# A hybrid encoder trunk on eight cores: gMLP mixing by 64-column stationary tiles, own orders for steps 0, 1 and 8, and another order of loads

### What does this kernel compute?

```python
for l in range(DEPTH):
    ada = cond @ w_ada[l] + b_ada[l]
    shift, scale, gate = jnp.split(ada, 3, axis=-1)
    h = _rms(x) * norm_gain[l]
    h = h * (1.0 + scale[:, None, :]) + shift[:, None, :]
    proj = h @ w_in[l]
    q, k, v, g_attn, u, v_gm, g_gm = jnp.split(proj, splits, axis=-1)
    attn = _windowed_gqa(...)      # 8 heads of 64, 2 kv heads, +-128 tokens, ALiBi, sink
    gm = _chunked_gmlp(u, v_gm, w_s[l], b_s[l])
    y = jnp.concatenate([attn * jax.nn.silu(g_attn), gm * jax.nn.silu(g_gm)], axis=-1)
    x = x + gate[:, None, :] * (y @ w_out[l])

def _chunked_gmlp(u, vg, w_s, b_s):   # 8 groups of 64 columns, chunks of 128 tokens
    vn = _rms(vg.reshape(b, nc, CHUNK, N_GM_GROUPS, GM_GROUP_DIM))
    sv = jnp.einsum('gts,bcsge->bctge', w_s, vn) + b_s.T[None, None, :, :, None]
    return u * sv.reshape(b, s, D_GM)
```

### What was edited?

- The mixing multiplies each group of 64 columns of normalised v as a stationary tile of 64 columns, and writes its own half of the PSUM partitions. Before, each group sat in a tile of 128 columns whose other 64 were zero, and every product wrote all partitions. VectorE writes `vn` instead of `vnpad`; two memsets of GpSimd and TensorE's wait for them go.
- Steps 0, 1 and 8 have their own orders on TensorE, ScalarE and VectorE (`first`, `second`, `eighth`); the other steps keep theirs.
- GpSimd's queue has WsT and u of layer 0 ahead of the x blocks of unit 3. SyncE's queue loads the gate biases, and x of unit 4 behind them, once u has landed, where it was gg.
- Wout lies in two halves, each contiguous, in DRAM and SBUF.

```diff
-    Wout = sb("Wout", [128, 8, D], BF16)
+    Wout = sb("Wout", [128, 2, 8, 512], BF16)
...
             for gr in range(8):
-                m = nc.tensor.matmul(o[:, (gr // 2) * 128:(gr // 2 + 1) * 128], lhsT=vnpad[i][:, gr, :],
+                h = slice(64 * (gr % 2), 64 * (gr % 2) + 64)
+                m = nc.tensor.matmul(o[h, (gr // 2) * 128:(gr // 2 + 1) * 128], lhsT=vn[i][:, gr * 64:(gr + 1) * 64],
                                      rhs=WsT[:, p.l, gr, :], start=False, stop=(gr == 7), skip_group_check=True)
...
         def first(a, n):
-            project(a, "ga", 0, 0, s_ga, s_sg)
-            project(a, "ga", 1, 2, s_ga, s_sg)
-            project(a, "gg", 0, 1, s_gg, s_sgg)
-            project(a, "gg", 1, 7, s_gg, s_sgg)
-            for r in range(3):
-                score(a, 0, 0, r)
+            project(a, "ga", 0, bD, s_ga, s_sg)
+            score(a, 0, 0, 0)
+            score(a, 0, 0, 1)
+            project(a, "ga", 1, bA, s_ga, s_sg)
+            project(a, "gg", 0, bC, s_gg, s_sgg)
+            score(a, 0, 0, 2)
+            score(a, 0, 1, 0)
+            score(a, 0, 1, 1)
+            project(a, "gg", 1, bB, s_gg, s_sgg)
+            score(a, 0, 1, 2)
+            score(a, 1, 0, 0)
+            weigh(a, 0, 0)
+            score(a, 1, 0, 1)
+            vgm(a, 0, bD)
+            score(a, 1, 0, 2)
+            weigh(a, 0, 1)
+            vgm(a, 1, bA)
+            score(a, 1, 1, 0)
+            project(a, "u", 0, bC, s_u, s_ug)
+            project(a, "u", 1, bB, s_u, s_ug)
+            gmlp(a, 0, bD)
+            score(a, 1, 1, 1)
+            score(a, 1, 1, 2)
+            weigh(a, 1, 0)
+            gmlp(a, 1, bA)
+            weigh(a, 1, 1)
+            turn(n, 0, bC)
+            turn(n, 1, bB)
+
+        def second(g):
+            score(a, 0, 0, 0)
+            score(a, 0, 0, 1)
+            project(a, "ga", 0, bD, s_ga, s_sg)
+            project(a, "ga", 1, bA, s_ga, s_sg)
...
+            project(a, "gg", 1, bB, s_gg, s_sgg)
+            gate0(0, bA)
+            project(a, "u", 1, bD, s_u, s_ug)
...
+            gate0(1, bB)
+            k_norm(kvs[0], bC)
+            out(prev, 0, 0, bD)
...
+        def eighth(g):
...
+            out(prev, 1, 0, bB)
+            turn(turns[0], 0, bC)
+            k_proj(kvs[0], bA)
+            score(a, 0, 1, 0)
+            weigh(a, 0, 0)
+            score(a, 0, 1, 1)
+            k_norm(kvs[0], bA)
+            turn(turns[0], 1, bD)
+            score(a, 0, 1, 2)
+            out(prev, 1, 1, bB)
+            score(a, 1, 0, 0)
+            vgm(a, 0, bC)
+            k_proj(kvs[1], bD)
+            project(b, "q", 0, bA, s_q, s_qn)
+            project(a, "u", 1, bB, s_u, s_ug)
+            k_norm(kvs[1], bD)
+            v_proj(kvs[0], bC)
+            q_norm(b, 0, bB)
+            weigh(a, 0, 1)
+            score(a, 1, 0, 1)
+            v_proj(kvs[1], bD)
+            gmlp(a, 0, bB)
...
         def v_norm(p, i, bk):
-            nc.vector.tensor_tensor(out=to, in0=ps[bk].rearrange("p (pr two e) -> p pr two e", two=2, e=64), in1=by,
+            nc.vector.tensor_tensor(out=vn[i].rearrange("p (g e) -> p g e", e=64),
+                                    in0=ps[bk].rearrange("p (g e) -> p g e", e=64), in1=_bc_last(ssv[i][:], 64),
                                     op=ALU.mult).then_inc(s_vn, 1)
...
-                c = slice(h * 512, (h + 1) * 512)
-                nc.gpsimd.dma_start(out=Wout[:, :, c], in_=w_out[l][:, :, c]).then_inc(d_wo[h], 16)
+                nc.gpsimd.dma_start(out=Wout[:, h], in_=w_out[l, h]).then_inc(d_wo[h], 16)
...
-        nc.gpsimd.memset(vnpad[0][:], 0.0)
-        nc.gpsimd.memset(vnpad[1][:], 0.0).then_inc(s_zero, 1)
...
         load_sec(0, "vg")
-        load_x(units[3])
         nc.gpsimd.dma_start(out=WsT[:, 0], in_=wsT_d[0]).then_inc(d_wst[0], 16)
         load_sec(0, "u")
+        load_x(units[3])
...
         sy.wait_ge(s_rb, DEPTH)
-        sy.wait_ge(d_w["gg"], 16)
+        sy.wait_ge(d_w["u"], 16)
```

More of the change, by code:

```diff
@@ L105, in build_program @@
     bs_d = dram("bs", [4, DEPTH, 512], F32, IN)
-    w_out = dram("w_out", [DEPTH, 128, 8, D], F32, IN)
+    w_out = dram("w_out", [DEPTH, 2, 128, 8, 512], F32, IN)
     e_d = dram("econst", [128, 1024], BF16, IN)
@@ L152, in build_program @@
     ssv = [sb(f"ssv{i}", [128, 8], F32) for i in range(2)]
-    vnpad = [sb(f"vnpad{i}", [128, 8, 128], BF16) for i in range(2)]
+    vn = [sb(f"vn{i}", [128, 512], BF16) for i in range(2)]
     PT = [sb(f"PT{i}", [128, 512], BF16) for i in range(6)]
@@ L180, in build_program @@
         at += 8 * n
-    wo_flat = Wout.rearrange("p k n -> p (k n)")
+    wo_flat = Wout.rearrange("p h k n -> p (h k n)")
     ada0_st = [WB[:, 2048 * i:2048 * (i + 1)] for i in range(3)]
@@ L204, in build_program @@
     s_eps, s_stg, s_rbh, s_rbl, s_rb = sem("s_eps"), sem("s_stg"), sem("s_rbh"), sem("s_rbl"), sem("s_rb")
-    s_cond, s_condbc, s_es, s_kg8, s_zero, s_zer, s_far = (
-        sem("s_" + n) for n in ("cond", "condbc", "es", "kg8", "zero", "zer", "far"))
+    s_cond, s_condbc, s_es, s_kg8, s_zer, s_far = (
+        sem("s_" + n) for n in ("cond", "condbc", "es", "kg8", "zer", "far"))
     s_ada0, s_g0, s_ada1, s_adad, s_gc = (sem("s_" + n) for n in ("ada0", "g0", "ada1", "adad", "gc"))
@@ L480, in out @@
                     y = yTm[:, c - 4, i * 128:(i + 1) * 128]
-                m = nc.tensor.matmul(o[:], lhsT=y, rhs=Wout[:, c, hf * 512:(hf + 1) * 512],
+                m = nc.tensor.matmul(o[:], lhsT=y, rhs=Wout[:, hf, c, :],
                                      start=(c == 0), stop=(c == 7))
@@ L512, in step @@
             score(a, 0, 1, 2)
[L513 to L520, removed]
+            out(prev, 1, 1, bA)
+            if b:
                 project(b, "q", 0, bB, s_q, s_qn)
@@ L524, in step @@
             v_proj(kvs[0], bC)
[L525 to L529, removed]
-            project(a, "u", 1, bD, s_u, s_ug)
[L531 to L536, removed]
+            project(a, "u", 1, bD, s_u, s_ug)
             gmlp(a, 0, bA)
@@ new lines, in first @@
+            score(a, 1, 1, 2)
[5 more added lines that the diff above has]
+        def second(g):
+            prev, a, b = at_step(g)
+            turns, kvs = turn_at(g), kv_at(g)
+            score(a, 0, 0, 0)
+            score(a, 0, 0, 1)
+            project(a, "ga", 0, bD, s_ga, s_sg)
+            project(a, "ga", 1, bA, s_ga, s_sg)
+            score(a, 0, 0, 2)
+            score(a, 0, 1, 0)
+            project(a, "u", 0, bC, s_u, s_ug)
+            project(a, "gg", 0, bD, s_gg, s_sgg)
+            project(a, "gg", 1, bB, s_gg, s_sgg)
+            gate0(0, bA)
+            project(a, "u", 1, bD, s_u, s_ug)
+            score(a, 0, 1, 1)
+            vgm(a, 0, bA)
+            weigh(a, 0, 0)
+            score(a, 0, 1, 2)
+            k_proj(kvs[0], bC)
+            gate0(1, bB)
+            k_norm(kvs[0], bC)
+            out(prev, 0, 0, bD)
+            score(a, 1, 0, 0)
+            v_proj(kvs[0], bB)
+            weigh(a, 0, 1)
+            score(a, 1, 0, 1)
+            project(b, "q", 0, bA, s_q, s_qn)
+            out(prev, 0, 1, bB)
+            q_norm(b, 0, bC)
+            out(prev, 1, 0, bD)
+            out(prev, 1, 1, bC)
+            score(a, 1, 0, 2)
+            gmlp(a, 0, bB)
+            score(a, 1, 1, 0)
+            vgm(a, 1, bD)
+            score(a, 1, 1, 1)
+            score(a, 1, 1, 2)
+            turn(turns[-1], 0, bC)
+            project(b, "q", 1, bA, s_q, s_qn)
+            out(a, 0, 0, bB)
+            weigh(a, 1, 0)
+            q_norm(b, 1, bC)
+            weigh(a, 1, 1)
+            out(a, 0, 1, bD)
+            turn(turns[-1], 1, bC)
+            gmlp(a, 1, bB)
@@ new lines, in eighth @@
+        def eighth(g):
+            prev, a, b = at_step(g)
+            turns, kvs = turn_at(g), kv_at(g)
+            score(a, 0, 0, 0)
+            score(a, 0, 0, 1)
+            project(a, "gg", 0, bA, s_gg, s_sgg)
+            score(a, 0, 0, 2)
+            project(a, "ga", 0, bB, s_ga, s_sg)
+            project(a, "u", 0, bC, s_u, s_ug)
+            project(a, "ga", 1, bD, s_ga, s_sg)
+            project(a, "gg", 1, bA, s_gg, s_sgg)
+            out(prev, 1, 0, bB)
+            turn(turns[0], 0, bC)
+            k_proj(kvs[0], bA)
@@ L571, in first @@
             score(a, 0, 1, 1)
+            k_norm(kvs[0], bA)
+            turn(turns[0], 1, bD)
             score(a, 0, 1, 2)
-            vgm(a, 0, 0)
-            weigh(a, 0, 1)
[L575 to L578, removed]
+            out(prev, 1, 1, bB)
+            score(a, 1, 0, 0)
+            vgm(a, 0, bC)
+            k_proj(kvs[1], bD)
+            project(b, "q", 0, bA, s_q, s_qn)
+            project(a, "u", 1, bB, s_u, s_ug)
+            k_norm(kvs[1], bD)
+            v_proj(kvs[0], bC)
+            q_norm(b, 0, bB)
+            weigh(a, 0, 1)
+            score(a, 1, 0, 1)
+            v_proj(kvs[1], bD)
+            gmlp(a, 0, bB)
+            vgm(a, 1, bC)
+            score(a, 1, 0, 2)
```

(217 more changed lines are left out.)

### What did one profiled run look like?

The page is one execution under the profiler, slowest core; times in us unless marked ns, Lnnn a source line. Parts: engine busy times, 40 slices in busy tenths (PEclk is TensorE's granted clock), DMA queues, the critical chain, the costliest instruction groups (busy, mean ns, idle before and its releaser), DMA issues.

```text
span 690.6 us, 14548 instructions; the slowest of 8 cores (684.2 to 690.6 us)
## 1 busy us (share of the span) xinstructions
PE 612.0 (89%) x4977; PEld 441.5 (64%) x5045; DVE 439.8 (64%) x769; ACT 399.2 (58%) x760; POOL 132.4 (19%) x162
## 2 busy tenths in 40 slices
PE   0169499999999999999997899799999999999994
PEld 0157276577767776767675576567676767676751
DVE  0284355757767675858686577558586867676664
ACT  2126735565757565756674475557575757575650
POOL 7033001203030212020212213020202020202010
PEclk9999889999999999999999899999999999999997
DMA  8999996655546262212217729220202020100001
GB/s 137 207 204 180 238 159 91 150 126 130 116 116 131 93 122 62 93 62 92 83 43 122 170 75 171 75 88 37 92 33 92 32 93 32 63 32 31 32 32 61
DMA packets 20515, 68.99 MB, mean 100 GB/s; under 512 B 2004, under 2 KB 6228, under 8 KB 19036
## 3 DMA queue, kind: packets, MB, share of 16 engines
q0 software_dynamic: 9920, 30.94, 27.5%
q1 hardware_dynamic: 10524, 37.13, 15.5%
HBM read 79.07 MB, written 17.83 MB: 140 GB/s over the span
## 4 chain that ended last, share of the span: by engine, by line
PE 81%; DMA 8%; ACT 3%; issue 3%; DVE 2%; POOL 1%; another core or an unknown queue 1%; ACTq 0%; DVEq 0%; POOLq 0%
PE ps L402 34%; PE ps L481 16%; PE ps L413 8%; PE ps L448 6%; DMA sb_WA<-w_q 6%; PE ps L464 6%; DMA sb_Wout<-w_out 3%; PE ps L371 2%; PE ps L357 2%; PE ps L425 2%; PE ps L388 2%; PE ps L433 1%; PE ps L422 1%; ACT sb_PT L713 1%
## 5 line engine op out<-in xcount | busy, mean ns | idle before, releaser
L402 PE MATMUL ps<-sb_hT,sb_WA 128*128 128x256 bf16 x1920 | 224.0, 275 | 8.1 <-DMA sb_WA<-w_u 5.4
L402 PEld LDWEIGHTS ps<-sb_hT,sb_WA 128*128 128x128 bf16 x1920 | 188.5, 99 | 35.2 <-issue 9.2
L713 ACT ACTIVATE sb_PT<-ps 128x512 bf16<-128x512 f32 x204 | 114.2, 586 | 17.3 <-PE ps L448 16.8
L1184 POOL COPY sb_Kz<-sb_Kn 64x1536 bf16<-64x1536 bf16 (+1 forms) x40 | 56.4, 1409 | 208.4 <-DVE sb_Kn L869 205.8
L1196 POOL TENSOR_TENSOR sb_rden<-sb_rden,sb_sg 128x512 f32<-128x512 f32 x34 | 39.3, 1155 | 255.0 <-ACT sb_rden L722 255.0
L448 PE MATMUL ps<-sb_Qz,sb_Kz 128*128 128x256 bf16 x408 | 72.1, 275 | 7.5 <-ACT sb_PT L713 7.3
L481 PE MATMUL ps<-sb_Wout,sb_yTa 128*128 128x512 bf16 x239 | 66.5, 389 | 12.0 <-DVE sb_yTa L948 4.9
L481 PE MATMUL ps<-sb_Wout,sb_yTm 128*128 128x512 bf16 x271 | 71.1, 385 | 0.1
L887 DVE TENSOR_TENSOR sb_ug<-ps,sb_sgg 128x512 bf16<-128x512 f32 x34 | 23.5, 692 | 65.7 <-PE ps L402 65.7
L413 PE MATMUL ps<-sb_WA,sb_hT 128*128 128x512 bf16 x262 | 64.5, 382 | 0.6
L960 DVE TENSOR_TENSOR ps<-ps,sb_gate_bc 128x512 f32<-128x512 f32 x68 | 47.2, 694 | 23.4 <-PE ps L481 23.3
(11 more groups left out here) (114 smaller groups left out, 757.3 us busy)
## 6 DMA issues: line engine op xcount, KB each, us to landing
x<-sb_xres SPq DMA_DIRECT2D x18, 512.0 KB, 3.2
sb_xres<-x SPq DMA_DIRECT2D x17, 512.0 KB, 4.2
out<-sb_xres SPq DMA_DIRECT2D x16, 512.0 KB, 2.8
sb_xres<-xin SPq DMA_DIRECT2D x14, 512.0 KB, 5.2
sb_WB<-ada POOLq DMA_DIRECT2D x12, 512.0 KB, 10.9
sb_Wout<-w_out POOLq DMA_DIRECT2D x4, 1024.0 KB, 42.5
sb_Wout<-ada POOLq DMA_DIRECT2D x4, 512.0 KB, 25.2
sb_spare<-ada POOLq DMA_DIRECT2D x4, 512.0 KB, 15.6
```

Source lines behind the costliest of these rows:

```text
L402: m = nc.tensor.matmul(pj[:, jj * 256:(jj + 1) * 256], lhsT=W[:, kc, c0:c0 + 128], rhs=H[:, kc, :], start=(kc == 0), stop=(kc == 7))
L713: nc.scalar.activation(out=PT[kv * 3 + r][:], in_=ps[3 + t % 2][:], func=AF.Exp).then_inc(s_pt, 1)
L1184: nc.gpsimd.tensor_copy(out=Kz[kv][half, :, c:c + n.w], in_=bass.AP(tensor=v.tensor, offset=v.offset, ap=[list(v.ap[0]), [0, 6], list(v.ap ...
```

### How fast was the old version?

| | |
|---|---|
| time, median of 3 runs | 694.01 us (693.91 to 695.11) |
| the profiled execution's own time | 691.66 us |
| its span, slowest core | 690.6 us (cores 684.2 to 690.6) |
| TensorE (PE) busy | 612.0 us, 89% of the span |
| VectorE (DVE) busy | 439.8 us, 64% |
| ScalarE (ACT) busy | 399.2 us, 58% |
| GpSimd (POOL) busy | 132.4 us, 19% |
| chain that ended last | PE 81%, DMA 8%, ACT 3%, issue 3%, DVE 2% |

### What was predicted before the run?

The prediction took TensorE, busy 89% of the span, as the bound. It summed 8 (step 0), 5 (step 8), 4 (mixing) and 1 (Wout) to 18 us, so 694 - 18 = 676 us, range 666 to 687.

### Faster or slower?

The edit saved 1.3% of the run time.

The changed kernel takes 685.55 us (median; 685.13 to 686.0), the kernel before in the same call 694.07: ratio 0.9874, 95% interval 0.9857 to 0.9891. It is 8.5 us faster, less than half of the 18 that were forecast, and at the upper end of the range of 666 to 687 us: 9.5 us above the 676 that were named.

What follows compares the result with a forecast made beforehand.

Steps and rivals of the forecast that it cites:

- 5 us of 7: Step 8: its own order, with the second unit's work spread out, wins 5 of 7 us of TensorE waits and low clock.
- 8 us off step 0: Step 0: of 12.9 us in waits for u and exponentials and in low clock, 8 were counted as won.
- its sentence on the other side: Later x and gate biases stall steps 0 and 1 beyond the 8 us; tile-width drains eat the rest: 697 us; slower 0.04.
- TensorE's wait for u in step 0: Step 0: this 5.4 us wait should end by loading u ahead of two x blocks and the gate biases.
- spreading the scores among the projections: Step 0: should hide most of three TensorE waits, 6.1 us in all, for exponentials that free the score banks.
- the 4 us in the sum: 34 mixings, 15.3 us in all: two 64-column tiles side by side would halve it, 7.6 us; 4 counted.
- 1 us for its contiguous halves: Wout loads: contiguous halves may cut about 1 us from a later wait.

### Why was the prediction half right?

Faster was right, the cause was half right, and the size was not: 18 us were forecast, 8.5 came. The gain is that of steps 8 and 9 (8.7 and 5.1 us on the mean core), and most of what is missing was lost at the start, where all up to step 3 got 8.2 us longer, because x of one unit, sent behind u, came late.

**The main cause of the gain.** Step 8, where two units of keys and values have to be made, one of them half of layer 1, takes 37.4 us in its own order instead of 46.1 on the mean core. Put alone into the kernel before, that order gave a ratio of 0.9877, the gain of the whole change (0.9874). TensorE's two waits of 3.67 and 2.15 us and the clock of 0.78 behind them are gone. The prediction said 5 us of 7; it was 8.7.

**The start: the failed step.** The prediction took 8 us off step 0, because u and the scores would come without waits. The start did get shorter, by 6.4 us up to step 1. But step 1 got 11.6 us longer and step 2 3.0 longer, so the part ends 8.2 us worse, 16 us from the forecast. Most of that is one line: SyncE holds the gate biases, and x of unit 4 behind them, until u has landed (unit 4 is a pair of token blocks that step 1 has to normalise). x is issued at 78 us instead of 64 and lands at 107 and 113 us; ScalarE, whose order in step 1 has the squares of that x ahead of an exponential, stands for 7.2 and 4.6 us; TensorE waits 10.65 us for the exponential and then works at the lower of its two clock levels (granted 0.50 from 118 to 122 us). With that line alone put back the ratio went from 0.9874 to 0.9722, step 1 from 54.3 to 41.5 us, and all up to step 3 got 9.6 us shorter. With the line kept and the squares moved behind the exponentials the ratio was 0.9768 and step 1 took 45.8 us. So it takes both, late data and a fixed order that has it in front. The prediction had named this stall, in its sentence on the other side, but priced it at nothing in the sum: it counted the wait that a load order ends and not the load that it sends to the back. The rows gave a warning: the DMA engines were full (0.98) from 88 to 97 us, so a megabyte sent behind u was likely to land late.

The rest of the 8 us was too much as well. With the line put back, all up to step 3 takes 174.3 us on the mean core. It is 175.7 in the kernel before, and 178.1 in the kernel before with only step 8 changed, which ran on the same chip: a gain of 1.4 to 3.8 us. On the mean core TensorE's wait for u in step 0, 4.0 us before, is down to 1.0 (and to nothing in the changed kernel). But its waits for exponentials, which the prediction wanted mostly hidden by spreading the scores among the projections, are 5.0 us where they were 4.9 (4.0 in the changed kernel). And step 2 stays long, at 39.4 us: TensorE is idle in it for 3.1 us on the mean core, as in the changed kernel (3.2), and was for 0.9 before. So late x of unit 4 is not the cause there. In the changed kernel's trace TensorE waits in step 2 for 2.0 and 0.6 us behind ScalarE, which waits 4.0 us for the next unit's x. That x can be loaded only after the outputs that the new step 1 puts later: the store ahead of it is issued 13.5 us before step 2 begins, where it was 18.1. That this is the whole of step 2's loss was not tried.

**The mixing: right mechanism, wrong balance.** Two tiles of 64 columns do run side by side: in one mixing of the changed kernel two products have begun within 4 ns at 605.18 us, the next two at 605.26, and the eight take 0.35 us to what follows instead of 0.45. But TensorE lets 0.31 us pass between the bias product, a tile of 128 columns, and the first tile of 64, where it was 0.22. So the whole takes 0.66 us, as before, and the 4 us in the sum were nothing: steps 3 to 7, with ten mixings, take 177.5 us in both kernels, and with the padding put back they take 177.5 again. The prediction had the change of width in its sentence on the other side and priced it at less than the gain. The Trainium skill, TensorEngine Tiling (Array Packing), Key Properties, says that changing the tiling mode drains TensorE. By that, two changes to a mixing each cost a drain, and the trace agrees, with about 0.1 us more ahead of the tiles of 64, and with 0.15 us from the last pair's start to the next product, where the last product of before was 0.06 ahead of it.

**Wout: underpriced, and paid for.** The prediction took 1 us for its contiguous halves. TensorE's wait for Wout in step 9, in the kernel before

```profile
PE ps L481 <- DMA sb_Wout<-w_out: 4.5, 1, 4.5
```

is gone, and step 9 takes 34.1 us instead of 39.2. With the old layout put back in the changed kernel it takes 39.4, so this is the layout's. Yet with that layout the ratio was 0.9868, no worse, because step 1 fell from 54.3 to 45.1 us at the same time: Wout of layer 0 is in flight beside the late x, and in fewer, larger packets it leaves x less of the DMA engines. From 97 to 101 us x gets 0.18 MB beside the new layout and 0.60 MB beside the old one (x took 29.3 and 34.5 us to land beside the new layout, 22.7 and 24.8 beside the old one). With x early, the old layout did cost time: the ratio went from 0.9722 to 0.986. The Trainium skill, DMA: Bandwidth & Descriptors, Queues, rings and completion order, says that each DMA engine takes its queues in turn, a whole packet at a time. By that a queue with larger packets gets a larger share; the traces agree: in those four us the two queues move 55 and 51 packets beside the new layout, 165 and 165 beside the old one, and the packets of Wout are 8 KB and 1 KB.

**The sum.** On the mean core: -6.4 at the start, +11.6 in step 1, +3.0 in step 2, -8.7 in step 8, -5.1 in step 9 and +0.4 behind it, -5.2 us; between the slowest cores of the two profiled runs it is 5.8, and in the timed runs 8.5.

### What carries over to other kernels?

When a load is moved ahead of others, list what is now behind it, and for each of those the engine that meets it first and what stands behind that meeting in the engine's order; where the DMA engines are full, the price of the one sent back belongs in the sum beside the wait that ends. Two changes to loads that overlap in time cannot be priced apart: here a better layout showed no gain until the load that it crowded out had been moved. Small products in narrow tiles pay off only where enough of them stand together to cover the change of tile width at both ends; here eight of 56 ns were not enough. An order that should hide waits has to be checked for those waits alone: here the spread scores hid at most 1 us of them.

### What did the runs show of the hardware?

- Products into the two halves of the columns start in pairs, 4 ns apart or less, and the pairs are 80, 56 and 56 ns apart, where single products of 128 columns were 56 ns apart before. Passing from a 128-column tile to 64-column tiles takes about 0.1 us more than to another 128-column tile (0.31 against 0.22 us behind the same bias product), and so does the way back (0.15 against 0.06 us).
- The two halves of layer 1's Wout took 9.7 and 11.8 us to land on the mean core when contiguous, and 11.8 and 17.0 with the old layout put back. Layer 0's made x of another queue take 29.3 and 34.5 us instead of 22.7 and 24.8.
- Where two queues were loaded at once, they moved nearly the same number of packets (55 and 51, or 165 and 165, in four us), so the one with the larger packets got the larger share: 0.45 MB against 0.18 with packets of 8 KB, 0.17 against 0.60 with packets of 1 KB.
- The time is that of the slowest core, and cores differ most where they wait for loads: with SyncE's order undone and the old Wout layout step 9 takes 36.2 us on one core and 43.7 on another, while step 8, in which TensorE waits for no load, takes 37.4 or 37.5 on all.
